# Two first up chunks of each FFN taken whole, after both token halves, instead of in two token passes

### What is the reference?

```python
# block of the first kind, its FFN (D_FF = 4096)
m = rmsnorm(h, norm_mlp_pre[i])
m = jnp.square(jax.nn.relu(jnp.einsum('bsd,df->bsf', m, w_up[i])))
m = jnp.einsum('bsf,fd->bsd', m, w_down[i])
h = h + rmsnorm(m, norm_mlp_post[i])
...
# block of the second kind, its two FFNs (D_FF_2 = 2816)
def swiglu(u, w_in, w_out):
    gate, up = jnp.split(u @ w_in, 2, axis=-1)
    return (jax.nn.silu(gate) * up) @ w_out
h = swiglu(rmsnorm_2(x, ffn1_pre_g[l]), ffn1_w_in[l], ffn1_w_out[l])
x = x + 0.5 * rmsnorm_2(h, ffn1_post_g[l])
h = hybrid_mixer(...)
x = x + rmsnorm_2(h, mix_post_g[l])
h = swiglu(rmsnorm_2(x, ffn2_pre_g[l]), ffn2_w_in[l], ffn2_w_out[l])
x = x + 0.5 * rmsnorm_2(h, ffn2_post_g[l])
```

### What was edited?

In all six FFNs TensorE first transposes the second half of the tokens (`turned0`), waits until the split of both halves is complete (`x_in(1, 7)`), and then takes every up chunk, the first two too, whole with `pair(s, j % 2, event)`, in which the token half `t` is None.

```diff
--- before.py
+++ after.py
@@ -1431,15 +1431,11 @@
                     for n, (kind, j) in enumerate(order[:tail_at]):
                         s = s0 + n
                         if n == 0:
-                            for t in range(2):
-                                for i in range(2):
-                                    pair(s + i, i, event, t)
-                                if t == 0:
-                                    turned0()
+                            turned0()
+                            x_in(1, 7)
                             xs_seen[0] += 4
-                        elif kind == "up":
-                            if n > 1:
-                                pair(s, j % 2, event)
+                        if kind == "up":
+                            pair(s, j % 2, event)
                         else:
                             arrive(s)
                             pe.wait_ge(sem["hid"], hid0 + hid_of(j, event))
```

### What did one profiled run look like?

One profiled execution on the slowest core, in us unless ns is written; L12 is line 12 of the kernel. 1 busy time (PEld: TensorE's weight loads), 2 busy tenths in 40 slices (PEclk: granted clock), 3 DMA queues, 4 the chain that ended last, 5 costly groups with the idle time before them and its releaser, 6 DMA issues.

```text
span 2585.4 us, 31545 instructions
## 1 busy us (share of the span) xinstructions
PE 2478.4 (96%) x13172; PEld 2121.3 (82%) x13172; DVE 1556.3 (60%) x1731; ACT 1206.8 (47%) x1470; POOL 79.2 (3%) x173
## 2 busy tenths in 40 slices
PE   7989999998999899999999999999999999999998
PEld 7878887977888788797888878888878888887887
DVE  4656556465655665577557556556557755755554
ACT  3364444255444554454544345445445544444543
POOL 0010001010000000000000000000000000000000
PEclk9999999799999999999999999999999999999999
DMA  4303554311455365453455535545545435554453
GB/s 168 139 17 125 202 205 163 131 66 58 176 190 195 134 226 182 176 199 141 153 204 182 207 123 206 185 157 215 193 163 190 174 137 210 181 195 152 168 194 130
DMA packets 61197, 427.34 MB, mean 165 GB/s; under 512 B 6784, under 2 KB 6784, under 8 KB 11136
## 3 DMA queue, kind: packets, MB, share of 16 engines
q1 hardware_dynamic: 61056, 425.32, 45.4%
HBM read 424.25 MB, written 1.05 MB: 164 GB/s over the span
## 4 chain that ended last, share of the span: by engine, by line
PE 86%; DVE 6%; ACT 4%; issue 2%; POOL 1%; DMA 1%; SPq 0%; DVEq 0%; ACTq 0%; POOLq 0%
PE ub L1365 23%; PE ub L1366 11%; PE acc L1348 6%; PE acc L1350 6%; PE ub L1348 6%; PE acc L1349 6%; PE ub L1349 6%; PE ub L1350 6%; DVE wlo L800 3%; PE ub L1563 2%; ACT whi L457 2%; PE acc L1356 2%; PE acc L1358 2%; PE acc L1357 2%; DMA raw<-in_w 1%
## 5 line engine op out<-in xcount | busy, mean ns | idle before, releaser
L800 DVE TENSOR_TENSOR wlo<-raw,whi 128x2048 fp32r<-128x2048 f32 x388 | 888.5, 2290 | 382.6 <-ACT whi L457 382.2
L1365 PE MATMUL ub<-xhl,whi 128*128 128x512 f32 (+1 forms) x2752 | 938.8, 393 | 13.1 <-DVE xhl L838 13.1
L457 ACT ACTIVATE whi<-raw 128x2048 fp32r<-128x2048 f32 x388 | 741.2, 1910 | 218.5 <-DMA raw<-in_w 95.2
L1366 PE MATMUL ub<-xhl,wlo 128*128 128x256 f32 (+1 forms) x2752 | 754.5, 274 | 0.0
L1365 PEld LDWEIGHTS ub<-xhl,whi 128*128 128x128 f32 x2752 | 525.5, 191 | 122.9 <-DVE wlo L800 14.4
L1366 PEld LDWEIGHTS ub<-xhl,wlo 128*128 128x128 f32 x2752 | 528.9, 192 | 2.4
L1348 PE MATMUL acc<-whi,bhl 128*128 128x512 f32 x736 | 289.6, 393 | 3.9 <-DVE bhl L1146 3.1
L1350 PE MATMUL acc<-whi,bhl 128*128 128x512 f32 x736 | 287.0, 390 | 0.0
L1349 PE MATMUL acc<-wlo,bhl 128*128 128x512 f32 x736 | 286.9, 390 | 0.0
L1348 PE MATMUL ub<-whi,xhl 128*128 128x512 f32 x448 | 177.3, 396 | 8.5 <-DVE wlo L800 6.3
L1349 PE MATMUL ub<-wlo,xhl 128*128 128x512 f32 x448 | 174.8, 390 | 0.0
(11 more groups left out here) (261 smaller groups left out, 3061.3 us busy)
## 6 DMA issues: line engine op xcount, KB each, us to landing
raw<-in_w SPq DMA_DIRECT2D x388, 1024.0 KB, 4.8
gain<-in_gains SPq DMA_DIRECT2D x20, 512.0 KB, 6.2
par<-in_par SPq DMA_DIRECT2D x2, 1068.0 KB, 7.0
DEC<-in_decay SPq DMA_DIRECT2D x2, 768.0 KB, 6.2
H<-in_x SPq DMA_DIRECT2D x2, 512.0 KB, 5.9
out_h<-H SPq DMA_DIRECT2D x4, 256.0 KB, 2.2
par<-in_par SPq DMA_DIRECT2D x2, 419.0 KB, 8.1
PT<-in_p SPq DMA_DIRECT2D x2, 256.0 KB, 8.3
```

The source lines that it names most:

```text
L457: do(act.activation(whi[:, s % RING, :], raw[:, s % RAW, :], ACT.Copy), counts["w_hi"])
L800: do(dve.tensor_tensor(wlo[:, s % RING, :], raw[:, s % RAW, :], whi[:, s % RING, :].bitcast(f32), ALU.subtract), counts["w_lo"])
L1365: pe.matmul(both, w_h, x[:, :, c], start=first, stop=False, skip_group_check=True)
L1366: return pe.matmul(both[:, 1, :], w_l, x[:, 0, c], start=False, stop=last, skip_group_check=True)
```

### How long did it take before?

| | us |
|---|---|
| median of 3 runs | 2584.8 |
| lowest and highest | 2579.6, 2587.91 |
| profiled execution, its own time | 2587.21 |
| its span in the profile | 2585.4 |
| TensorE matmul busy | 2478.4 (96%) |
| VectorE busy | 1556.3 (60%) |
| ScalarE busy | 1206.8 (47%) |
| mean granted TensorE clock | 0.979 |

### What happened to the run time?

| | before | after |
|---|---|---|
| median | 2584.16 us | 2609.89 us |
| lowest to highest | 2579.6 to 2587.91 | 2606.96 to 2617.76 |
| span of the profiled execution | 2585.4 | 2605.2 |
| mean granted TensorE clock | 0.979 | 0.973 |

A forecast was written before the change was run, and what follows sets the result against it. TensorE's order was taken to bound the kernel at each FFN's start. Added work 21.6, second low part 3.5 and clock 5 us sum to 30 us more: predicted 2614 us, range 2606 to 2624.

The forecast's parts named there:

- The sums that the norm needs are finished before the passes, so the input comes when it did: At each FFN start: no release rests on the early passes, so the input's second half arrives when it did.
- 3.6 us more work behind the input in each start: Behind the input at each FFN start: two whole chunks, 11.1 us, replace second-half passes, 7.5 us; 21.6 us over six.
- The wait for the second low part costs an estimated 0.6 us a start: Ahead of each start's first matmul behind the transposes: TensorE also awaits VectorE's second low part; 3.5 us in all.
- About 3 us lost to the clock in each start, 5 us more in all: Six starts, some 9 us idle: lower clock loses about 3 us each, about 11 in all before; 5 us more.
- Nothing later absorbs it: After the starts: TensorE is busy 96% of the span and the ring's weights arrive with room, so the delay stays.

### Why was the prediction right, and the term that it oversized?

The changed kernel took 2609.9 us, where 2614 was predicted with a range of 2606 to 2624. The direction, the mechanism and nearly the size held; the term for the clock was about twice too large. Everything below is read at the six starts of the feed-forward networks, from the end of the stage before to the first matmul of the third up chunk, in one profiled execution of each kernel. They grew by 28.3 us in all: 22.6 of work behind the input, 3.1 of waiting for it and 2.6 of clock. The prediction had 21.6 + 3.5 + 5 = 30 us.

**The main cause is work moved out of a wait.** Before, TensorE multiplied two chunks with the first half of the tokens while VectorE, ScalarE and GpSimd normed the second half. That wait of 8.76 us (from the end of the stage before to the transposes of the second half) is as long after the change as before it, so taking the passes out of it won nothing. Behind the input now stand two whole chunks, 11.20 us at full clock, in place of two passes with the second half of the tokens, 7.43 us: 3.77 us in each of six FFNs, 22.6 us of the 28.3 us. It was shown by running the changed kernel with the early passes put back and their result thrown away: TensorE idled 1.42 us ahead of the transposes (1.41 before the change), the mean granted clock was 0.981 (0.979), and the kernel still took 2607.6 us, 25 us over the kernel before.

**"The sums that the norm needs are finished before the passes, so the input comes when it did": right.** From the end of the stage before to the transposes took 8.76 us in both kernels in five starts. In the third, the transposes had been waiting for the early passes, and now begin 0.58 us sooner, but VectorE's split of the input stands behind a weight split either way: it starts 9.34 us after the end of the stage before, in both kernels. VectorE in the first start, before and after the change:

```profile
225.88 2.28 DVE L800 TENSOR_TENSOR wlo<-raw,whi 128x2048 fp32r<-128x2048 f32 x1
228.08 1.28 DVE L838 TENSOR_TENSOR xhl<-acc,xhl 128x512 fp32r<-128x512 f32 x2
```

```profile
221.28 2.29 DVE L800 TENSOR_TENSOR wlo<-raw,whi 128x2048 fp32r<-128x2048 f32 x1
223.48 1.28 DVE L838 TENSOR_TENSOR xhl<-acc,xhl 128x512 fp32r<-128x512 f32 x2
```

The transposes ran at the low clock, 1.97 us for eight where they took 1.32, and even that cost nothing: the input's low part (L838) only starts when the weight split of 2.29 us (L800) ends, as it did before.

**"3.6 us more work behind the input in each start": right, 3.77 us.** The prediction's row gives 10.46 x 32 / 30 = 11.16 us for two whole chunks, where it wrote 11.1; that is 3.7 us a start, still nearer to what was measured. The path grew by less than the 7.5 us of early passes, since whole chunks are the cheaper shape. The two matmuls of one weight tile take 0.35 us to the next tile's with 512 + 256 columns and 0.233 us with 256 + 128, so half the columns cost two thirds of the time, while each weight load takes about 190 ns in both. At full clock weight loads are under way for all of 7.50 us of two half passes, and for 9.89 of 11.20 us of two whole chunks; that they set the pitch of the half passes fits this and isn't shown. The Trainium skill (TensorE: Matmul & The Clock Gate, LDWEIGHTS) puts a weight load's time by its columns, as P / 1.2 ns; for 128 columns that is an estimate of 107 ns, 213 ns for the two of a tile. The trace has about 190 ns for one load, so the duration doesn't agree; the spacing of the loads in the half passes, 233 / 2 = 117 ns, is near the estimate. With all four half passes behind the transposes the kernel took 2617.0 us. The chunks took 97.4 us in the six starts instead of 81.4, and still it was hardly slower at its starts (157.5 against 156.2 us), since its first passes filled the wait for the split.

**"The wait for the second low part costs an estimated 0.6 us a start": right, 0.5 us.** With a wait for each of the two parts ahead of its own tiles, the first matmul of the whole chunks came 3.56 us behind the start of the transposes instead of 4.06, 3.0 us in six starts.

**"About 3 us lost to the clock in each start, 5 us more in all": oversized.** Over the six starts the two whole chunks took 81.42 us, 14.2 us above full clock (6 x 11.2). Before, the passes behind the transposes took 56.16, 11.6 us above it (6 x 7.43). So the term was 2.6 us and not 5, and all of it is the third start, which had lost nothing before and lost 13.74 - 11.20 = 2.5 us now. In the others the loss was 2.3 us a start before and after. The step that failed was to take a longer idle stretch for a longer loss: the low clock now begins inside the idle stretch (in the first start 1.00 until 216.0 us and 0.50 from 217.0, with TensorE idle until 220.76), and costs nothing while TensorE stands. The Trainium skill (TensorE: Matmul & The Clock Gate, What's actually happening) has two states of the clock, 1.2 and 2.4 GHz; the trace agrees, with 0.64 us from one weight tile of a whole chunk to the next until 230.1 us, at a granted clock of 0.50, and 0.35 us after it, at 1.00.

**"Nothing later absorbs it": right as far as the medians tell.** The starts grew by 28.3 us, the ratio of the times gives 23 to 32. With one of the two chunks whole and the other in halves the starts grew by 17.1 us and the time, by its ratio, by 18. With all four half passes behind the transposes the starts grew by 29.7 us and the time by 33 (28 to 38). The two profiled spans alone would have said 19.8, since the one of before had a clock of 0.90 in an attention stage ahead of the change, where the other had 1.00.

### What carries over to other kernels?

A pass that is inefficient in itself can be worth keeping if it stands in a wait that something else sets: count what is left behind the wait (11.2 against 7.4 us here), not what TensorE does in all. Ask for each early piece of work whether what ends the wait depends on it; if not, as here, it costs nothing there. And read a change of a per cent at its own places, start by start: outside those places the two spans differed by 8.5 us, half of it in a stage ahead of the change, where the clock was 0.90 in one and 1.00 in the other.

### What was not expected of the hardware?

The clock's price didn't grow with the idle time. All of this is from one execution of each kernel. With 1.4 us idle, eight transposes and 2.2 us idle, the low clock cost on average 2.3 us in five starts; the third start, with no idle time ahead of the transposes and 1.94 us behind them, lost nothing. With 5.1 us (and 3.0 in the third start) idle ahead of the transposes, in the kernel that takes one chunk in halves, the loss was 2.9 us a start, the largest of all: the clock was still at 0.97 in the idle stretch and at 0.74 in the work behind it. With 8.8 us (6.6 in the third start) it was 2.4 us, since much of the low stretch had passed in idle time. Two other kernels had the same idle stretch ahead of the transposes, but their matmuls began sooner behind the transposes' start: 3.56 us where the first whole chunk waits by parts, 1.62 us with all four half passes late, instead of 4.06. Their losses were 1.9 and 1.4 us a start. In these traces what a wait cost by the clock depended on where the low stretch fell, and a shorter wait cost more than a longer one.
